# State stores moved from GpSimd's queue to SyncE's, behind the last weight transfer

### What is the reference?

```python
def trunk_layer(x, lw, mlstm_fn, conv_fn):
    xn = rmsnorm(x, g_mix)
    z = xn @ w_in + b_in                       # D_MODEL 2048
    zq, zk, zv, zi, zf, zo, zu, zc, zb, zga, zgb = jnp.split(z, _split_points(), axis=-1)
    ...
    h, m_state = mlstm_fn(q, k, v, ig, lf)     # m_state = (C_new, n_new, m_new)
    h_a = jax.nn.sigmoid(zo) * h
    conv_out, conv_state = conv_fn(zc * zu, w_conv)
    y_b = zb * conv_out
    merged = jax.nn.sigmoid(zga) * (h_a @ p_a) + jax.nn.sigmoid(zgb) * (y_b @ p_b)
    x = x + merged @ w_o
    u = jax.nn.relu(rmsnorm(x, g_ffn) @ w_up)
    x = x + (u * u) @ w_down
    return x, m_state, conv_state
```

### What does the change do?

The four stores leave GpSimd's program. SyncE issues them after its loop over all chunks, ahead of the y stores. The list of chunks is also built by a function, with a variable size for each chunk; CHUNK stays 2, so the chunks, their order and their bytes are the same, and so is the splitting of the last three chunks into single steps.

```diff
@@ block.sync
             for n in range(len(CHUNKS)):
                 load(n)
                 ...
+            sp.wait_ge(s_cnew, len(CR))
+            sp.dma_start(cs_out, cst[:]).then_inc(s_outC, 16)
+            sp.dma_start(cp_out, cpo[:]).then_inc(s_outC, 16)
+            sp.wait_ge(s_zl, 2)
+            sp.dma_start(z_out, zlast[:]).then_inc(s_out, 16)
+            sp.wait_ge(s_row, 1)
+            sp.dma_start(m_out, mo5[:]).then_inc(s_out, 16)
             for s, (k0, k1) in enumerate(Y_PARTS):
                 sp.wait_ge(s_yo, s + 1)
                 sp.dma_start(y_out[:, k0:k1], xg[:, k0:k1]).then_inc(s_outy, 16)
@@ block.gpsimd
             g.tensor_copy(zlast[:, :, HALO:], zcat[:, :, NT:NT + HALO]).then_inc(s_zl, 1)
-            pool.wait_ge(s_zl, 2)
-            pool.dma_start(z_out, zlast[:]).then_inc(s_out, 16)
...
-            pool.wait_ge(s_row, 1)
-            pool.dma_start(m_out, mo5[:]).then_inc(s_out, 16)
...
-                if s == STORED_AFTER:
-
-                    pool.wait_ge(s_cnew, len(CR))
-                    pool.dma_start(cp_out, cpo[:]).then_inc(s_outC, 16)
-                    pool.dma_start(cs_out, cst[:]).then_inc(s_outC, 16)
```

```diff
+def chunks():
+
+    out, g, kv = [], 0, 0
+    while g < NSTEP:
+        while kv < NKV and KV_AT[kv] + LEAD < g + CHUNK:
+            out.append(("kv", kv, 0))
+            kv += 1
+        end = OWN_AT if g < OWN_AT else OWN_AT + DB if g == OWN_AT else NSTEP
+        n = min(CHUNK, end - g)
+        out.append(("own" if g == OWN_AT else "w", g, n))
+        g += n
+    return out
```

More of the change, by code:

```diff
@@ L139 @@
 VALUES_AFTER = min(s for s in range(FF // SW) if END[ID[f"up{s}"]] + 6 > KV_END)
-STORED_AFTER = min(s for s in range(FF // SW) if END[ID[f"up{s}"]] + 6 > C0 + 16)
 R2 = END[ID["wo1"]] + 10
 LEAD = 2
[L144 to L152, removed]
+OWN_AT = START[ID["v"]]
+def chunks():
[9 more added lines that the diff above has]
+    return out
+CHUNKS = chunks()
+CHUNK_OF = {g: (n, g - g0) for n, (kind, g0, size) in enumerate(CHUNKS) if kind != "kv" for g in range(g0, g0 + size)}
+KV_CHUNK = [n for n, c in enumerate(CHUNKS) if c[0] == "kv"]
+SINGLE = [g for g in range(NSTEP - 6, NSTEP) if CHUNK_OF[g][1] > 0]
 RING = 8
@@ L286, in build @@
         landed = [sem(f"chunk_landed{s}") for s in range(RING)]
-        last_landed = [sem(f"second_step_landed{c}") for c in range(LAST)]
+        step_landed = {g: sem(f"step_landed{g - NSTEP}") for g in SINGLE}
         high_done, low_done, step_used = sem("high_done"), sem("low_done"), sem("step_used")
@@ L355, in load @@
             def load(n):
-                kind, c = CHUNKS[n]
+                kind, g0, size = CHUNKS[n]
                 if n >= RING:
-                    old, o = CHUNKS[n - RING]
-                    if old == "w":
-                        sp.wait_ge(step_used, CHUNK * (o + 1))
+                    old, o, used = CHUNKS[n - RING]
+                    if old != "kv":
+                        sp.wait_ge(step_used, o + used)
                     else:
@@ L364, in load @@
                 to = raw[:, n % RING].rearrange("p c n -> p (c n)")
[L365 to L372, removed]
+                if kind == "w":
+                    row = g0 - (DB if g0 > OWN_AT else 0)
+                    src = w_stream[row * P:(row + size) * P, :].rearrange("(p c) n -> p (c n)", p=P)
+                    first = [g for g in range(g0, g0 + size + 1) if g == g0 + size or g in SINGLE][0] - g0
+                    sp.dma_start(to[:, 0:SW * first], src[:, 0:SW * first]).then_inc(landed[n % RING], 16)
+                    for k in range(first, size):
+                        sp.dma_start(raw[:, n % RING, k], src[:, SW * k:SW * (k + 1)]).then_inc(step_landed[g0 + k], 16)
+                elif kind == "own":
+                    sp.dma_start(to[:, 0:SW * size], c_own).then_inc(landed[n % RING], 16)
                 else:
-                    sp.dma_start(to[:, 0:KVK * KVW], kv_w[c]).then_inc(landed[n % RING], 16)
+                    sp.dma_start(to[:, 0:KVK * KVW], kv_w[g0]).then_inc(landed[n % RING], 16)
             sp.dma_start(xown[:], x_own).then_inc(s_xown, 16)
@@ L559, in split @@
             def split(g):
-                n = CHUNK_OF[("w", g // CHUNK)]
-                if g % CHUNK == 0:
+                n, j = CHUNK_OF[g]
+                if j == 0:
                     act.wait_ge(landed[n % RING], 16 * (n // RING + 1))
-                elif n >= len(CHUNKS) - LAST:
-                    act.wait_ge(last_landed[n - len(CHUNKS)], 16)
+                elif g in SINGLE:
+                    act.wait_ge(step_landed[g], 16)
                 if g >= WR:
@@ L570, in split @@
                         c = slice(HALF * b, HALF * (b + 1))
-                        a.activation(wh[:, g % WR, c], raw[:, n % RING, g % CHUNK, c], ACT.Copy).then_inc(high_done, 1)
+                        a.activation(wh[:, g % WR, c], raw[:, n % RING, j, c], ACT.Copy).then_inc(high_done, 1)
                 else:
-                    a.activation(wh[:, g % WR], raw[:, n % RING, g % CHUNK], ACT.Copy).then_inc(high_done, 1)
+                    a.activation(wh[:, g % WR], raw[:, n % RING, j], ACT.Copy).then_inc(high_done, 1)
             def evacuate(i):
@@ L826, in split @@
                     dve.wait_ge(high_done, g + 1 + b)
-                    v.tensor_tensor(wl[:, n % RING, g % CHUNK, c], raw[:, n % RING, g % CHUNK, c], wh[:, g % WR, c].bitcast(F32),
+                    v.tensor_tensor(wl[:, n % RING, j, c], raw[:, n % RING, j, c], wh[:, g % WR, c].bitcast(F32),
                                     ALU.subtract).then_inc(low_done, 1)
@@ L1256, in weights @@
                 name, last = NAMES[i], STRIPS[i][4] - 1
-                low = wl[:, CHUNK_OF[("w", g // CHUNK)] % RING, g % CHUNK]
+                at, j = CHUNK_OF[g]
+                low = wl[:, at % RING, j]
                 if k == 0 and PLACE_BEFORE[i] is not None:
@@ L1347, in gates, with unsplit_chunk @@
                     ins.then_inc(s_gp, 1)
-            def unsplit_chunk(kind, c):
-                n = CHUNK_OF[(kind, c)]
+            def unsplit_chunk(c):
+                n = KV_CHUNK[c]
                 pe.wait_ge(landed[n % RING], 16 * (n // RING + 1))
@@ L1359, in keys_values @@
                     pe.wait_ge(posted, ID["wo0"] + 1)
-                w = unsplit_chunk("kv", c)[:, KVW * kk:KVW * (kk + 1)]
+                w = unsplit_chunk(c)[:, KVW * kk:KVW * (kk + 1)]
                 for n, (k0, nk) in enumerate(KEYS):
@@ L1564 @@
                "w_o": np.asarray(w_o)[0], "w_up": np.asarray(w_up)[0], "w_down": np.asarray(w_down)[0]}
-    w_stream = np.empty((NSTEP // CHUNK - 1, P, CHUNK, SW), np.float32)
-    own = START[ID["v"]], START[ID["v"]] + DB
-    for g, (i, k) in enumerate(STEPS[0:own[0]] + STEPS[own[1]:]):
+    w_stream = np.empty(((NSTEP - DB) * P, SW), np.float32)
+    for g, (i, k) in enumerate(STEPS):
+        n, j = CHUNK_OF[g]
+        kind, g0, size = CHUNKS[n]
+        if kind == "own":
+            continue
+        row = g0 - (DB if g0 > OWN_AT else 0)
+        block = w_stream[row * P:(row + size) * P].reshape(P, size, SW)[:, j]
         name, w, r0, c0, _ = STRIPS[i]
@@ L1575 @@
                 r1 = r0 + P * (n * k + b)
-                w_stream[g // CHUNK, :, g % CHUNK, c * b:c * (b + 1)] = weights[w][r1:r1 + P, c0:c0 + c]
+                block[:, c * b:c * (b + 1)] = weights[w][r1:r1 + P, c0:c0 + c]
         else:
-            w_stream[g // CHUNK, :, g % CHUNK] = weights[w][r0 + P * k:r0 + P * (k + 1), c0:c0 + SW]
-    w_stream = w_stream.reshape(NSTEP // CHUNK - 1, P, CHUNK * SW)
+            block[:] = weights[w][r0 + P * k:r0 + P * (k + 1), c0:c0 + SW]
     prompt = np.concatenate([np.asarray(meta_tokens), np.asarray(x_prompt)[0]], axis=0)
```

### Where does the old version spend its time?

The page is one execution under the profiler, slowest core; times in us unless marked ns, Lnnn a source line. Parts: engine busy times, 40 slices in busy tenths (PEclk is TensorE's granted clock), DMA queues, the critical chain, the costliest instruction groups (busy, mean ns, idle before and its releaser), DMA issues.

```text
span 828.1 us, 12144 instructions; the slowest of 8 cores (817.4 to 828.1 us)
## 1 busy us (share of the span) xinstructions
PE 712.3 (86%) x3178; PEld 436.8 (53%) x3178; DVE 660.6 (80%) x683; ACT 564.9 (68%) x630; POOL 89.4 (11%) x85
## 2 busy tenths in 40 slices
PE   3688999998998999798889989889977787787786
PEld 1344766654665788464455545545534333353575
DVE  2669798888778999999787777778877777887876
ACT  4578686776776778477666666668756666676664
POOL 1001004000000131300000101117121000000000
PEclk9979699997898999799999999999999999999998
DMA  8999999999899899999999999999999999999993
GB/s 271 316 350 346 337 336 327 342 346 344 276 303 344 281 335 343 345 339 332 343 344 339 331 341 347 337 330 343 342 316 334 336 347 341 339 337 340 343 331 134
DMA packets 39181, 271.31 MB, mean 328 GB/s; under 512 B 4481, under 2 KB 5025, under 8 KB 6998
## 3 DMA queue, kind: packets, MB, share of 16 engines
q1 hardware_dynamic: 38168, 267.70, 95.6%
q0 software_dynamic: 480, 2.35, 0.8%
q10 hardware_dynamic: 472, 0.51, 0.3%
HBM read 268.98 MB, written 1.55 MB: 327 GB/s over the span
## 4 chain that ended last, share of the span: by engine, by line
PE 40%; DMA 36%; DVE 9%; ACT 6%; issue 6%; POOL 2%; SPq 1%; DVEq 0%; ACTq 0%; POOLq 0%
PE ps L1226 39%; DMA raw<-in_w_stream 34%; DVE w_low L827 7%; ACT w_high L573 5%; POOL v_by_sequence L517 2%; DMA raw<-in_kv_w 2%; PE ps L1337 1%; SPq L372 0%; ACT x_all_T L607 0%; SPq L382 0%; POOL merged L494 0%; DVE x_T L1072 0%; DVE z_c L1045 0%; ACT L676 0%; PE ps L1415 0%
## 5 line engine op out<-in xcount | busy, mean ns | idle before, releaser
L827 DVE TENSOR_TENSOR w_low<-raw,w_high 128x1024 fp32r<-128x1024 f32 x499 | 603.7, 1248 | 145.2 <-ACT w_high L573 140.1
L573 ACT ACTIVATE w_high<-raw 128x1024 fp32r<-128x1024 f32 x497 | 501.7, 1050 | 206.0 <-DMA raw<-in_w_stream 111.6
L1226 PE MATMUL ps<-w_high,x_own_high_low 128*84 128x512 f32 x544 | 194.7, 441 | 20.6 <-ACT w_high L573 19.3
L1226 PE MATMUL ps<-w_low,x_own_high_low 128*84 128x512 f32 x544 | 185.1, 423 | 22.2 <-DVE w_low L827 20.9
L1226 PEld LDWEIGHTS ps<-w_low,x_own_high_low 128*84 128x84 f32 x544 | 80.9, 162 | 95.7 <-issue 69.9
L1226 PEld LDWEIGHTS ps<-w_high,x_own_high_low 128*84 128x84 f32 x544 | 80.4, 162 | 74.2 <-issue 51.5
L1226 PE MATMUL ps<-w_low,u_high_low 128*84 128x512 f32 (+1 forms) x320 | 87.1, 369 | 31.9 <-DVE w_low L827 31.4
L1226 PE MATMUL ps<-w_high,u_high_low 128*84 128x512 f32 (+1 forms) x320 | 85.4, 364 | 5.5 <-ACT w_high L573 5.2
L1226 PEld LDWEIGHTS ps<-w_low,u_high_low 128*84 128x84 f32 x320 | 41.6, 153 | 72.7 <-issue 70.7
L1226 PEld LDWEIGHTS ps<-consts,strip_rows 84*128 84x128 f32 (+1 forms) x544 | 70.1, 202 | 4.8 <-issue 1.0
L1226 PE MATMUL ps<-consts,strip_rows 84*128 84x42 f32 (+1 forms) x544 | 68.1, 288 | 0.2 <-ACT strip_rows L590 0.2
(11 more groups left out here) (263 smaller groups left out, 442.0 us busy)
## 6 DMA issues: line engine op xcount, KB each, us to landing
raw<-in_w_stream SPq DMA_DIRECT2D x245, 1024.0 KB, 16.7
raw<-in_kv_w SPq DMA_DIRECT2D x8, 384.0 KB, 13.3
raw<-in_w_stream SPq DMA_DIRECT2D x6, 512.0 KB, 18.8
x_tok<-in_x_all SPq DMA_DIRECT2D x2, 1024.0 KB, 25.2
C_state<-in_c_state POOLq DMA_DIRECT2D x1, 1032.0 KB, 12.7
c_sample_out<-C_state POOLq DMA_DIRECT2D x1, 1032.0 KB, 13.1
raw<-in_c_own SPq DMA_DIRECT2D x1, 1024.0 KB, 9.0
x_tok<-in_x_all SPq DMA_DIRECT2D x1, 640.0 KB, 33.4
```

The costliest lines, as they stand in the source:

```text
L573: a.activation(wh[:, g % WR], raw[:, n % RING, g % CHUNK], ACT.Copy).then_inc(high_done, 1)
L827: v.tensor_tensor(wl[:, n % RING, g % CHUNK, c], raw[:, n % RING, g % CHUNK, c], wh[:, g % WR, c].bitcast(F32), ALU.subtract).then_inc(low ...
L1226: return nc.tensor.matmul(out, lhsT, rhs, start=start, stop=stop, skip_group_check=True)
```

### What were the times without the change?

| what | value |
|---|---|
| time, median of 3 runs | 831.17 us (825.59 to 845.28) |
| profiled execution: its time, span of its slowest core | 829.91 us, 828.1 us |
| spans of the 8 cores | 817.4 to 828.1 us |
| busy share: TensorE, VectorE, ScalarE, GpSimd | 86%, 80%, 68%, 11% |
| SyncE's queue: MB, share of 16 engines | 267.70 MB, 95.6% |
| GpSimd's queue: MB, share of 16 engines | 2.35 MB, 0.8% |
| store of C_sample: size, issue to landing | 1032 KB, 13.1 us |
| store of C_prompt: size, issue to landing | 129 KB, 9.1 us |

### Did it help?

Run time went down by 0.61%.

| | before | after |
|---|---|---|
| median of all runs | 828.9 us | 823.64 us |
| lowest and highest | 825.59 and 845.28 us | 819.96 and 842.52 us |
| span of the profiled execution, slowest core | 828.1 us | 821.6 us |

The ratio after to before is 0.9939, 95% interval 0.9924 to 0.9953. Of 828.9 us that is 5.1 us (3.9 to 6.3 us) less. The highest runs of both kernels are disturbed ones, in which one half of the chip runs at a lower clock; the ratio leaves them out.

The account below looks back on a forecast made before the run. The prediction took weight transfers to bound the kernel where the change acts; moving the stores should give back 3.5 to 5.1 us, so 831.17 minus 4.2 gives 827.0 us, 8 times in 10 between 820.5 and 832.5 us.

Parts of the forecast that it names:

- Weight transfers bound the kernel from 607 us on: From 606.76 us the chain is mostly weight transfer; a byte taken out of the queues brings every later weight forward.
- The ring of eight slots: Mid-stream, part of the feared case: weights already waiting in the ring absorb the freed time; held unlikely.
- 3.5 us by the bytes of both stores at 342 GB/s: Stretch 606 to 622 us: C_sample and C_prompt, 1.19 MB together, cost 3.5 us by bytes alone; lower end of the gain.
- 5.1 us by the weights missing from the 16 us in which the stores ran: 606 to 622 us: 3.74 MB of weights moved against 5.47 MB at 342 GB/s; missing 1.73 MB are 5.1 us.
- 4.2 us taken: Gain chosen between 3.5 and 5.1 us and subtracted at the kernel's end, from 831.17 to 827.0 us.
- the starting point, 831.17 us: Time of the kernel before, from which the forecast subtracted 4.2 us to reach 827.0 us.
- The issues on GpSimd and the stores of z_last and m are off the path: GpSimd's issues and these two small stores were held off the path; the forecast counted only C_sample and C_prompt bytes.
- The stores run in an idle queue behind the last weights and are through 5 us before y: At the end, if the queue keeps order: stores run about 3.5 us, through near 820 us, over 5 us before y stores.
- The feared case: Stores issued at 797.66 us run beside the last weights, delaying them 3.5 us; end near 834.5 us; held unlikely.

### Why the prediction held, and which term came out low

The main cause: the stores of C_sample and C_prompt took transfer time from the weight stream while TensorE waited for weights, and behind the last weight the same stores run in time that nothing waits for. Moving them there took 5.1 us (3.9 to 6.3) off 828.9 us. With the C_sample store alone put back where it was, the kernel took 0.9990 of the time of before (0.9973 to 1.0006); with both C stores left out altogether it took 0.9940, the same as the changed kernel's 0.9939.

- *Weight transfers bound the kernel from 607 us on, so bytes taken out bring all later weights forward.* This held. Between GpSimd's squares of the last two up strips, where the stores had stood, the eight cores became 5.07 us faster in the mean (29.87 to 24.80 us), and the 193 us from there to the issue of y stayed within 0.3 us. The ring of eight slots absorbed nothing. In the stretch from 606 to 622 us TensorE's busy time rose from 11.04 to 13.41 us.

- *3.5 us by the bytes of both stores at 342 GB/s, the rate of the weights alone further on; 5.1 us by the weights missing from the 16 us in which the stores ran; 4.2 us taken.* Measured were 5.1 us (3.9 to 6.3). The price by bytes lies below that interval; the 4.2 us lie inside it, 0.9 us under the measured value. The account of the 16 us, 308 GB/s less the stores' 1.19 MB against 342 GB/s, gave the measured size, but in part by luck, as it was read on one core: on the eight cores of the same trace, from 2 us ahead of the issue of the C_prompt store to 14 us behind it, it gives 3.0 to 5.0 us, 4.3 in the mean. Over 50 us from the first of the two squares the weights moved are 15.23 MB before and 16.91 after in the mean of the cores; the 1.68 MB between them are 5.0 us at the 339 GB/s of the kernel after. Taking a value between the two put the forecast at 827.0 us, where the median came out at 823.64; part of that distance is the starting point, 831.17 us from three runs where 18 runs of before have a median of 828.9.

- *The issues on GpSimd and the stores of z_last and m are off the path.* Nothing speaks against it: with these left on SyncE, C_sample's store alone brought 4.2 of the 5.1 us back, and the rest is within the noise.

- *The stores run in an idle queue behind the last weights and are through 5 us before y.* They landed at 811.5 and 813.0 us, with y issued at 818.86: 5.9 us to spare. From the last split to y this core took 8.66 us, before 8.73; the means of the cores are 9.39 and 9.05, and 9.42 without C stores, so the stores did not lengthen the tail. The feared case, stores that delay the last weights by 3.5 us (which from 831.17 us would be 834.7 and not the 834.5 written down), did not come: the kernel without C stores is no faster. In the trace C_sample needed 20.5 us from its issue to its landing and the last weights a median of 19.7, which fits a queue that keeps its order. The Trainium skill's page "DMA: Bandwidth & Descriptors", section "Queues, rings and completion order", says that within a ring descriptors are consumed in order, and that a DMA engine takes turns, packet by packet, between the queues that have work for it. The traces agree so far as they show it: in mid-stream C_sample landed 21.7 us after its issue in the weights' own queue, and 11.8 and 11.4 us after it from GpSimd's and ScalarE's, where it had no weights ahead of it in line. That the turns go packet by packet no run here shows.

What stays open is what made the gain larger than the 3.5 us of the two stores' bytes. For C_sample alone, 1032 KB at 342 GB/s are 3.1 us. Over the changed kernel's time that store cost 4.2 us on GpSimd's queue, 3.6 us on ScalarE's and 1.9 us in SyncE's line; a read of the same size cost 2.8 us on GpSimd's and 1.7 us on SyncE's. The five average 2.8 us. Each has an interval of more than 1 us to either side, and the price by bytes lies within it or on its edge, so it is not shown that this transfer cost more than its bytes. No run put the C_prompt store back alone: with both stores in mid-stream GpSimd's two squares lie 29.87 us apart, with C_sample alone 28.98, and the 0.9 us between may be C_prompt's or noise. A transfer from another queue goes ahead of weights that are already in line and delays the engines at once (28.5 to 29.0 us between the squares, against 24.1 and 24.6 with the transfer in SyncE's line), which may be why those three are the dearer ones; but the runs show only the order, and for the read the time from the first square to y puts both queues alike (221.2 and 221.1 us). The Trainium skill's page "DMA: Bandwidth & Descriptors", section "Rules for kernel authors", holds that spreading transfers over queues brings no bandwidth, as all run on the same 16 DMA engines. The traces agree so far: over 50 us from the first square the kernel before, with stores in GpSimd's queue beside SyncE's, moved 329 GB/s in the mean of the cores, and the kernel after, without them, 339.

### What carries over to other kernels?

Where a kernel is bound by a stream of loads, a store that nobody waits for belongs behind the last load, if the dependent work after it is longer than the store: here some 9 us of tail hid 3.5 us of stores, and 5 us came off. To price such a move, count what the stream lost in the stretch where the store ran, not only the store's bytes, and count it on all cores: single cores gave 3.0 to 5.0 us here. Then check with two marks around that stretch and with the time from the second mark to the end, which shows whether the gain is given back.

### What did the runs show of the hardware that was not expected?

The time from issue to landing says little of what a transfer costs: in mid-stream C_sample landed 11.8 us after its issue from GpSimd's queue and cost the kernel 4.2 us, and 21.7 us after it from SyncE's and cost 1.9 us. And SyncE can be held by an issue itself: that of C_prompt, the second one behind the last weights, kept it for 3.86 us, where 344 to 386 ns were enough for a y store. Its 129 KB were not the reason. C_sample's 1032 KB just ahead of it took 0.56 us to issue; and where C_sample was issued by GpSimd, so that C_prompt came first, its issue took 0.40 to 1.12 us on the eight cores and that of z_last's 16 KB behind it 3.72 to 4.92 us. The place behind the weights decided it, and here SyncE had nothing else to do; what such a hold costs ahead of a load no run shows.
